# Samples' state matmuls of a hybrid decoder layer: one sample per 32-column strip of TensorE, rows spread over 128 partitions

### Which function is being tuned?

```python
inter = jnp.exp(a - m_row)
S = jnp.einsum('bhtd,bhsd->bhts', qc, kc) * jnp.exp(logD - m_row[..., None])
num = jnp.einsum('bhts,bhsv->bhtv', S, vc) + inter[..., None] * jnp.einsum('bhtd,bhdv->bhtv', qc, C)
den = jnp.sum(S, axis=-1) + inter * jnp.einsum('bhtd,bhd->bht', qc, n)
h = num / jnp.maximum(jnp.abs(den), jnp.exp(-m_row))[..., None]
# then h * rsqrt(mean(h * h) + EPS)
```

### What was edited?

The four samples' matmuls write to PSUM partitions 32b to 32b+15, so sample b lies on column strip b of TensorE; its 4 rows are the first 4 partitions of the strip. `EUS` becomes 128 columns wide (4 strips of 32, 4 of each in use), so that its product lands on the same partitions. `QM` shrinks to 28 columns; sample b's weights are the 16 columns from 4b, of which the first 4 are its own. The unit's rows in PSUM, `HTU`, `sc1` and the column of `exp(-m)` (`COLM`, turned from the new row buffer `MRS`) now span 128 partitions. The two transposes of `HTU` become fp32 matmuls with the weights `HTU` and the moving operand `pick`, the 16 columns of the identity that belong to the rows in use.

```diff
-    COLS = sb("COLS", [16, 2 * H, 3])
+    COLS = sb("COLS", [16, 2 * H, 2])
+    COLM = sb("COLM", [P, 2 * H])
...
-    MRR = sb("MRR", [H, T], scope=gates)
+    MRR = sb("MRR", [H, TP], scope=gates)
+    MRS = sb("MRS", [H, 2 * P], scope=gates)
...
-    QM = sb("QM", [P, 80], scope=mlstm)
-    EUS = sb("EUS", [P, 16], F32R, scope=mlstm)
+    QM = sb("QM", [P, 28], scope=mlstm)
+    EUS = sb("EUS", [P, 4, 32], F32R, scope=mlstm)
-    HTU = sb("HTU", [16, DV], scope=mlstm)
+    HTU = sb("HTU", [P, DV], scope=mlstm)
-    sc1 = sb("sc1", [16, 8], scope=mlstm)
+    sc1 = sb("sc1", [P, 8], scope=mlstm)
...
-        act.activation(COLS[:, :, MR], cs[:, :, MR], ACT.Exp, scale=-1.0).then_inc(s["cols_done"], 1)
+        act.activation(COLM[:], M[:, 1, 16:24], ACT.Exp, scale=-1.0).then_inc(s["cols_done"], 1)
...
-                last = act.activation(EUS[r:r + 16, :], EU[:], ACT.Copy)
+                last = act.activation(EUS[r:r + 16, :, 0:ST], EU[:].rearrange("p (b t) -> p b t", t=ST), ACT.Copy)
...
-            act.activation(HTU[:], M[0:16, 4, 0:DV], ACT.Square, accum_out=sc1[:, 0:1]).then_inc(s["ss_done"], 1)
+            act.activation(HTU[:], M[:, 4, 0:DV], ACT.Square, accum_out=sc1[:, 0:1]).then_inc(s["ss_done"], 1)
...
-        for kind, row in ((GM, GMR), (WS, WSR), (MR, MRR)):
-            for u in range(2):
-                ins = turn(M[0:16, 1, 8 * kind + H * u:8 * kind + H * u + H], row[:, TP + 16 * u:TP + 16 * u + 16])
+        for u in range(2):
+            for kind, row in ((GM, GMR), (WS, WSR)):
+                turn(M[0:16, 1, 8 * kind + H * u:8 * kind + H * u + H], row[:, TP + 16 * u:TP + 16 * u + 16])
+            ins = turn(M[:, 1, 8 * MR + H * u:8 * MR + H * u + H], MRS[:, P * u:P * u + P])
...
+        pick = ident.rearrange("p (b x) -> p b x", x=32)[:, :, 0:ST]
...
-            pe.matmul(M[0:16, 4, 0:DV + 2], EUS[:], VTU[:], start=True, stop=False)
+            pe.matmul(M[:, 4, 0:DV + 2], EUS[:].rearrange("p b x -> p (b x)"), VTU[:], start=True, stop=False)
             for b in range(4):
-                ins = pe.matmul(M[0:16, 4, 0:DV + 1], QM[:, 16 * b:16 * b + 16], CU[:, b, :], start=False, stop=(b == 3))
+                ins = pe.matmul(M[32 * b:32 * b + 16, 4, 0:DV + 1], QM[:, ST * b:ST * b + 16], CU[:, b, :], start=False, stop=True)
...
             for x in range(2):
-                ins = turn(M[:, 4, 320 + 16 * x:336 + 16 * x], HTU[:, P * x:P * x + P])
+                ins = pe.matmul(M[:, 4, 320 + 16 * x:336 + 16 * x], HTU[:, P * x:P * x + P], pick, start=True, stop=True)
...
+            link(dve.memset(MRS[:], 0.0))
+            dve.tensor_tensor(spread(MRS[:]), nat(MU), nat(NB0), sub).then_inc(s["gate_rows"], 1)
...
-            dve.tensor_scalar(HTU[:], M[0:16, 4, 0:DV], sc1[:, 7:8], None, ALU.mult).then_inc(s["ht_ready"], 1)
+            dve.tensor_scalar(HTU[:], M[:, 4, 0:DV], sc1[:, 7:8], None, ALU.mult).then_inc(s["ht_ready"], 1)
```

More of the change, by code:

```diff
@@ L874, in _ @@
         cp = M[:, 0, 0:NC * 3 * H].rearrange("p (c k h) -> p c k h", k=3, h=H)
-        cs = M[0:16, 1, 0:24].rearrange("p (k u) -> p u k", k=3)
+        cs = M[0:16, 1, 0:16].rearrange("p (k u) -> p u k", k=2)
         act.activation(COL[:, :, GM, :], cp[:, :, GM, :], ACT.Copy)
@@ L923, in phase2 @@
             act.wait_ge(s["unum_done"], c + 1)
-            act.activation(HTU[:], M[0:16, 4, 0:DV], ACT.Square, accum_out=sc1[:, 0:1]).then_inc(s["ss_done"], 1)
+            act.activation(HTU[:], M[:, 4, 0:DV], ACT.Square, accum_out=sc1[:, 0:1]).then_inc(s["ss_done"], 1)
             act.wait_ge(s["var_done"], c + 1)
             act.activation(sc4[:, 1, :], sc4[:, 5, :], ACT.Sqrt, bias=epsc[:, 0:1], scale=1.0 / DV)
-            act.activation(sc1[:, 1:2], sc1[:, 5:6], ACT.Sqrt, bias=epsc[0:16, 0:1], scale=1.0 / DV) \
+            act.activation(sc1[:, 1:2], sc1[:, 5:6], ACT.Sqrt, bias=epsc[:, 0:1], scale=1.0 / DV) \
                .then_inc(s["std_done"], 1)
@@ L1729, in units, with spread @@
             return ap[:, TP:T].rearrange("p (u b t) -> p b u t", u=2, t=ST)
+        def spread(ap):
+            return ap.rearrange("p (u b x) -> p b u x", u=2, x=32)[:, :, :, 0:ST]
         def nat(ap):
@@ L1772, in gate_max @@
             dve.tensor_tensor(chunks(WSR), chunks(G), mul, sub)
-            dve.tensor_tensor(MRR[:, 0:TP], MU[:, 0:TP], NB0[:, 0:TP], sub)
+            dve.tensor_tensor(MRR[:], MU[:, 0:TP], NB0[:, 0:TP], sub)
             dve.tensor_tensor(units(RR), m0, nat(MU), sub)
@@ L1776, in gate_max @@
             dve.tensor_tensor(units(WSR), nat(G), mus, sub)
-            dve.tensor_tensor(units(MRR), nat(MU), nat(NB0), sub).then_inc(s["gate_rows"], 1)
+            link(dve.memset(MRS[:], 0.0))
+            dve.tensor_tensor(spread(MRS[:]), nat(MU), nat(NB0), sub).then_inc(s["gate_rows"], 1)
         gate_sums()
@@ L1830, in phase2 @@
             dve.tensor_tensor(IB[:], q, IB[:], ALU.mult)
-            dve.tensor_tensor(QM[:].rearrange("p (b x) -> p b x", x=20)[:, :, 0:ST], ZU[:, 0, :].rearrange("p (b t) -> p b t", t=ST),
-                              IU[:].rearrange("p (b t) -> p b t", t=ST), ALU.mult).then_inc(s["qi_done"], 1)
+            dve.tensor_tensor(QM[:, 0:16], ZU[:, 0, :], IU[:], ALU.mult).then_inc(s["qi_done"], 1)
             lo(T2_ + 4 * c + 2, 0)
@@ L1848, in phase2 @@
             dve.wait_ge(s["eu_hi"], c + 1)
-            dve.tensor_tensor(EUS[64:80, :], EU[:], EUS[0:16, :].bitcast(F32), ALU.subtract).then_inc(s["p_done"], 1)
+            dve.tensor_tensor(EUS[64:80, :, 0:ST], EU[:].rearrange("p (b t) -> p b t", t=ST), EUS[0:16, :, 0:ST].bitcast(F32), ALU.subtract).then_inc(s["p_done"], 1)
             nsel = NT_[:].rearrange("p (x u) -> p u x", u=2 * H)[:, bass.ds(c, 1), :].rearrange("p u x -> p (u x)")
@@ L1884, in phase2 @@
             dve.wait_ge(s["ss_done"], c + 1)
-            den, denu = M[:, 0:H, DV], M[0:16, 4, DV:DV + 1]
+            den, denu = M[:, 0:H, DV], M[:, 4, DV:DV + 1]
             mark(stt(sc4[:, 2, :], den, -1.0, col[:, MR, :], ALU.mult, ALU.max))
-            link(stt(sc1[:, 2:3], denu, -1.0, cols[:, MR:MR + 1], ALU.mult, ALU.max))
+            link(stt(sc1[:, 2:3], denu, -1.0, COLM[:, bass.ds(c, 1)], ALU.mult, ALU.max))
             mark(dve.tensor_tensor(sc4[:, 2, :], den, sc4[:, 2, :], ALU.max))
```

### What does the profiler show before the change?

How to read it: one execution, slowest core, us unless ns; L and a number is a source line. 1 busy time by engine, 2 the same in 40 slices (tenths; PEclk the granted TensorE clock), 3 DMA queues, 4 the chain that set the end, 5 groups by cost and what they waited for, 6 DMA issues and landing times.

```text
span 1757.0 us, 31596 instructions
## 1 busy us (share of the span) xinstructions
PE 1702.5 (97%) x11702; PEld 1639.7 (93%) x11702; DVE 1033.3 (59%) x1936; ACT 649.2 (37%) x1261; POOL 162.6 (9%) x182
## 2 busy tenths in 40 slices
PE   8999999999999999999999978999999999999997
PEld 3799999999999999999999967999999999999996
DVE  3733433455445544532325479888888867767788
ACT  5443332233322332221223235666666622232223
POOL 0000000000000000000000020000000034444452
PEclk9999999999999999999999988999999999999999
DMA  9446454223322331021123421666666866666642
GB/s 318 126 128 193 145 157 121 75 68 90 92 58 67 91 102 49 23 83 48 48 75 86 127 68 45 250 232 232 232 233 244 323 240 247 233 241 244 239 173 111
DMA packets 209637, 261.72 MB, mean 149 GB/s; under 512 B 18699, under 2 KB 162999, under 8 KB 209574
## 3 DMA queue, kind: packets, MB, share of 16 engines
q1 hardware_dynamic: 202854, 252.22, 43.1%
q10 hardware_dynamic: 6720, 8.67, 1.4%
HBM read 181.95 MB, written 78.90 MB: 148 GB/s over the span
## 4 chain that ended last, share of the span: by engine, by line
PE 89%; DVE 7%; issue 1%; DMA 1%; ACT 1%; SPq 0%; DVEq 0%; ACTq 0%
PE PS L1281 45%; PE PS L1498 34%; PE PS L1205 2%; PE PS L1334 1%; PE PS L1225 1%; DMA araw<-in_w_ada 1%; DVE RG L1569 1%; DVE XX L1569 1%; PE PS L1409 1%; PE PS L1415 1%; PE PS L1401 1%; PE PS L1403 1%; PE PS L1209 1%; DVE WHL L2037 1%; PE PS L1273 0%
## 5 line engine op out<-in xcount | busy, mean ns | idle before, releaser
L1498 PE MATMUL PS<-XX,WHL 128*128 128x264 f32 x5376 | 671.9, 287 | 24.0 <-DVE XX L1569 10.5
L1498 PEld LDWEIGHTS PS<-XX,WHL 128*128 128x128 f32 x5376 | 666.6, 191 | 29.5 <-DVE XX L1569 12.2
L1281 PE MATMUL PS<-XH,whi 128*128 128x352 f32 x1728 | 563.1, 326 | 1.8 <-issue 1.8
L1281 PE MATMUL PS<-XH,wlo 128*128 128x352 f32 x1728 | 556.8, 322 | 0.0
L1281 PE MATMUL PS<-XL,whi 128*128 128x352 f32 x1728 | 556.0, 322 | 0.0
L1281 PEld LDWEIGHTS PS<-XH,whi 128*128 128x128 f32 x1728 | 325.4, 188 | 7.1 <-issue 5.3
L1281 PEld LDWEIGHTS PS<-XL,whi 128*128 128x128 f32 x1728 | 326.3, 189 | 0.9
L1281 PEld LDWEIGHTS PS<-XH,wlo 128*128 128x128 f32 x1728 | 325.6, 188 | 0.0
L1574 DVE TENSOR_TENSOR wlo<-raw,whi 128x1024 fp32r<-128x1024 f32 x72 | 88.0, 1223 | 107.5 <-ACT whi L803 106.6
L697 POOL TENSOR_TENSOR WS_<-WR 128x256 f32<-128x256 f32 (+1 forms) x32 | 24.6, 769 | 1364.9 <-DMA WR<-in_w_up 1009.6
L803 ACT ACTIVATE whi<-raw 128x1024 fp32r<-128x1024 f32 x72 | 75.9, 1054 | 122.4 <-PE PS L1281 118.8
(11 more groups left out here) (331 smaller groups left out, 1723.5 us busy)
## 6 DMA issues: line engine op xcount, KB each, us to landing
xd_d<-RG SPq DMA_DIRECT2D x105, 528.0 KB, 2.7
XX<-xd_d SPq DMA_DIRECT2D x105, 528.0 KB, 6.2
raw<-in_w_in SPq DMA_DIRECT2D x64, 512.0 KB, 5.0
araw<-in_w_ada SPq DMA_DIRECT2D x48, 512.0 KB, 5.4
WR<-in_w_up SPq DMA_DIRECT2D x16, 1024.0 KB, 6.1
WR<-in_w_down SPq DMA_DIRECT2D x32, 512.0 KB, 3.5
zp_d<-zr ACTq DMA_DIRECT2D x16, 512.0 KB, 2.7
Z<-zp_d SPq DMA_DIRECT2D x8, 1024.0 KB, 5.8
```

The costliest lines, as they stand in the source:

```text
L1281: ins = pe.matmul(PB[:, bank, 0:BLK], w[:, w0:w0 + P], x[:, k, a0:a1], start=(k == 0 and j == 0), stop=(k == n_k - 1 and j == 2))
L1498: ins = pe.matmul(acc(ACC[i])[:, u, :], w[wx], x[xx], start=(i < 4 and k == 0 and j == 0), stop=(k == n_k - 1 and j == 2), skip_group_chec ...
```

### How fast was the old version?

| | |
|---|---|
| time, median of 3 | 1756.37 us (1754.69 to 1760.46) |
| profiled execution | 1758.69 us, span 1757.0 us |
| TensorE matmul busy | 1702.5 us, 97% |
| VectorE, ScalarE, GpSimd busy | 1033.3 us (59%), 649.2 us (37%), 162.6 us (9%) |
| chain that ended last, by engine | PE 89%, DVE 7%, issue 1%, DMA 1%, ACT 1% |
| granted TensorE clock, mean | 0.987 |
| phase 2 in the chain | from about 283 us to about 753 us |

### Did it help?

The edit saved 0.61% of the run time.

The changed kernel takes 1746.1 us (median of 4 runs, 1745.45 to 1748.14) against 1756.75 us before (4 runs): ratio 0.9939, 95% interval 0.9926 to 0.9951, so 10.7 us or 0.6% faster. The profiled execution has a span of 1744.3 us.

What follows compares the result with a forecast made beforehand. TensorE was taken to bound phase 2, so a shorter stretch between its 72-matmul products would come off the end eight times. The sum was 1756.4 - 5.5 (overlap) + 1.8 (HTU products) = 1752.7 us, range 1746 to 1758.5.

Steps and rivals of the forecast that it cites:

- The bound: Phase 2: TensorE's matmuls form the chain of waits, so a shorter stretch between 72-matmul products comes off the end, eight times.
- if passes start in program order: Eight state passes between wide products: five steps instead of eight, 0.69 us less per chunk, 5.5 us in eight.
- The price of the HTU products: HTU turns become fp32 products: four passes about 0.44 us against 0.22, 1.8 us dearer in eight chunks.
- The slower kernel that did not come: State passes: strips do not overlap, three strip changes pay 0.33 us each, 7.9 us; 1766.1 us; slower given 0.06.
- The weight loads' gap of 0.33 us: Between the EUS matmul (L1407) and the first state pass (L1409): the 0.33 us gap was expected to stay.
- the likeliest case: Whole kernel: five steps of state passes, less 5.5 us, HTU products plus 1.8 us, giving 1752.7 us.
- The case of full overlap: State passes: all strips side by side, two steps stay, 1.38 us less per chunk, 11.0 us in all; 1747.2 us.

### Why was the prediction right on the place and wrong on the size?

The main cause of the gain is that matmuls on different column strips (groups of 32 of TensorE's 128 columns) run side by side. The four samples' state matmuls are eight passes, since each fp32 matmul leaves two in the trace. Before, they took 1.84 us in each of the eight steps of phase 2, one after the other; after, 0.56 us, four at a time: 1.28 us less, 10.2 us in eight steps, of 10.7 us measured (1756.75 to 1746.1 us). With all four put back on one strip, and everything else of the change kept, the eight passes took 1.84 us again and the kernel 1755.95 us.

- **The bound.** The prediction said that TensorE's stretch between the wide products (the runs of 72 matmuls) lies on the path to the end, so that a shorter one comes off whole. It did: phase 2 in the chain went from 458.47 to 447.81 us, 10.7 us less, and one of its steps from 57.58 to 56.20.
- **The step that failed: "if passes start in program order".** By it the prediction counted five rounds of passes instead of eight and priced the overlap at 5.5 us. There were two rounds. With the samples paired on two strips in an order that would need seven rounds by that rule, the stretch took 0.99 us, and in the alternating order, which would need five, 0.98 us: four rounds in both, the number of passes on one strip. From these, 0.56, 0.98 and 1.84 us for two, four and eight rounds, one round is about 0.215 us and the fixed part about 0.13. The Trainium skill, "TensorE: Matmul & The Clock Gate", Part 3 (What overlaps and what doesn't), says that matmuls start and end strictly in program order; the starts of matmuls on different strips in the runs with two strips contradict that, and the measurement decides. Of their ends these runs say nothing. The same part's rule that column tiles run concurrently is borne out: 1.84 / 0.56 is 3.3 times for four strips.
- **The price of the HTU products, 1.8 us, was wrong, in its sign too.** These are the two fp32 products with `pick` that replace the turns (transposes) of HTU. The price was taken from fp32 products with 128-row weights (0.11 us a pass) against 0.22 us for both turns, and left out what stands beside the turns. The four passes took 0.36 us, and the three KU products ahead of them (those that renew the samples' states) became 0.09 us quicker. With the turns put back alone, the stretch from the first KU product to the second matmul of the next wide product was 1.02 us against 1.05. Besides, wide products of the same 72 matmuls got another length: with the turns the next one took 11.80 us in the chain, with the products 11.54.
- **The slower kernel that did not come.** The prediction's rival charged each change of strip 0.33 us. In the changed kernel four passes on four strips had started within 0.02 us of the first.
- **The rest.** The weight loads' gap of 0.33 us between the EUS matmul and the first state pass was forecast to stay. It became 0.23 us, as the load of the wider EUS took 0.19 us and not 0.10; from start to start the two matmuls stayed 0.40 us apart. VectorE and ScalarE kept their busy times within 1 us.

The four kernels with and without each part, by the length of a step:

| | HTU by two turns | HTU by two products |
|---|---|---|
| all samples on one strip | 57.58 us (before) | 57.32 us |
| one sample per strip | 56.29 us | 56.20 us (after) |

The strips alone bring 1.29 us, the products alone 0.26, both 1.38 and not 1.55, mainly since the product behind the eight passes is 0.14 us longer in the changed kernel (11.79 us in the chain, against 11.65 in the three other kernels). What sets these two or three lengths of one and the same product was not settled; no run here isolates it.

So the likeliest case, 1752.7 us, missed by 6.6 us. The overlap is 4.7 of them (10.2 for 5.5), and the HTU products about 2.5: they were charged 1.8 us and by the step lengths 56.29 and 56.20 gave 0.7 back. That this makes 7.2 is within the spread of the runs. The case of full overlap, given as 1747.2 us, is the one that came, with two of its terms off in opposite directions (11.0 us of gain for 10.2, and 1.8 of cost where 0.7 came back); that its 1.38 us a step is also the measured difference of a step is chance, for it was meant for the passes alone. Luck, too, is the place in the range: 1746.1 lies 0.1 us above its lower end, 1746, and one of the four runs lies below it.

### What carries over to other kernels?

Small matmuls that fill few columns and stand on TensorE's critical path are worth spreading over column strips: the stretch then costs as many passes as the fullest strip has, in both program orders that were run here. Price it as passes per strip times the time of one pass, plus a fixed part, here 0.215 us for 257 fp32 columns plus 0.13, from stretches of two, four and eight passes. What the spread layout adds around it has to be priced with the matmuls beside it, from start to start across the whole group, and not by its own rows alone.

### What did the runs show of the hardware?

- Passes of different strips start side by side even where the program puts all four passes of one strip first: two strips took 0.99 us in that order and 0.98 us in the alternating one, one strip 1.84.
- Wide products of 72 equal fp32r matmuls took 11.45 to 11.80 us in the chain, at a granted clock of 1.00 in all six traces. In the two kernels with the transposes from 16 partitions the next one took 11.80, in the four with the products of 128-row weights 11.54. What stands directly ahead does not explain it all: behind the same passes on four strips the wide product took 11.79 us in the changed kernel and 11.65 with the turns put back. The cause is open.
